# Two of the four gather-and-scatter blocks of each expert pair placed between chunks of the gate-and-up product

### What does this kernel compute?

```python
def moe_ffn(h, w_router, router_bias, w_gate, w_up, w_down, ws_gate, ws_up, ws_down):
    ...
    def expert_block(args):
        e, tok, wr = args
        xb = h[tok]
        y = (jax.nn.silu(xb @ w_gate[e]) * (xb @ w_up[e])) @ w_down[e]
        return y * wr[:, None].astype(h.dtype)

    ys = lax.map(expert_block, (block_e, row_tok.reshape(NB, EXPERT_BLOCK), row_w.reshape(NB, EXPERT_BLOCK)))
    routed = jax.ops.segment_sum(ys.reshape(R, D), row_tok, num_segments=N)
    shared = (jax.nn.silu(h @ ws_gate) * (h @ ws_up)) @ ws_down
    return routed + shared
```

### Which lines change?

On TensorE the first and second block of each pair move from behind the whole gate-and-up product to behind its second and third chunk; the third stays behind the fourth chunk. The waits ahead of the first block move with it. ScalarE and VectorE take their copies and additions for these two blocks ahead of the activation, and VectorE makes the pick matrix right behind the last gather copy.

```diff
@@ TensorE, in the chunk loop and behind it
                         mi.then_inc(ex["gu_free"], 1)
-
-                    pe.wait_ge(ex["zero"], b * 3 + 3)
-                    pe.wait_ge(ex["y_split"], it * 4 + START)
-                    pe.wait_ge(ex["pt_ok"], it + START)
-                    if half == 0:
-                        pe.wait_ge(ex["pick_ok"], b * (QUADS + 2) + (four * 2 + (u // 2 + 2)))
-                    for j in range(3):
-                        gather_block(4 * half + j, j, pair * 2 + (4 + j // 2))
-                        scatter(pair, (2 * j, 2 * j + 1))
+                        if c == 1:
+                            pe.wait_ge(ex["zero"], b * 3 + 3)
+                            pe.wait_ge(ex["y_split"], it * 4 + START)
+                            pe.wait_ge(ex["pt_ok"], it + START)
+                            if half == 0:
+                                pe.wait_ge(ex["pick_ok"], b * (QUADS + 2) + (four * 2 + (u // 2 + 2)))
+                        if c > 0:
+                            gather_block(4 * half + c - 1, c - 1, pair * 2 + (4 + (c - 1) // 2))
+                            scatter(pair, (2 * c - 2, 2 * c - 1))
                     pe.wait_ge(ex["a_ok"], it + 1 + START)
@@ ScalarE
+                    gathered(buf, 4 * half, pair * 4 + 8)
                     act.wait_ge(ex["gu_free"], it * 4 + 4 + START)
                     nc.scalar.activation(eth[:, :], bank[3][:, 0:FE], ACT.Tanh, scale=0.5).then_inc(ex["th_ok"], 1)
-                    for j in (0, 2):
-                        gathered(buf, 4 * half + j, pair * 4 + (8 + j))
+                    gathered(buf, 4 * half + 2, pair * 4 + 10)
@@ VectorE
+                    dve.wait_ge(ex["acc_ok"], b * (8 * PAIRS + 8) + pair * 8 + START)
+                    add_out(pair, (0, 1))
+                    gathered(buf, 4 * half + 1, pair * 4 + 9)
+                    add_out(pair, (2, 3))
                     dve.wait_ge(ex["th_ok"], it + 1)
...
-                    dve.wait_ge(ex["acc_ok"], b * (8 * PAIRS + 8) + pair * 8 + START)
-                    add_out(pair, (0, 1))
-                    gathered(buf, 4 * half + 1, pair * 4 + 9)
-                    add_out(pair, (2, 3, 4, 5))
+                    add_out(pair, (4, 5))
                     gathered(buf, 4 * half + 3, pair * 4 + 11)
                     add_out(pair, (6, 7))
+                    if half == 1:
+                        choose(four * 2 + (u // 2 + 2))
...
                     weigh(pair + 1)
-                    if half == 1:
-                        choose(four * 2 + (u // 2 + 2))
```

### Where does the old version spend its time?

The page is one execution under the profiler, slowest core; times in us unless marked ns, Lnnn a source line. Parts: engine busy times, 40 slices in busy tenths (PEclk is TensorE's granted clock), DMA queues, the critical chain, the costliest instruction groups (busy, mean ns, idle before and its releaser), DMA issues.

```text
span 2340.1 us, 32829 instructions
## 1 busy us (share of the span) xinstructions
PE 2240.4 (96%) x12790; PEld 1624.9 (69%) x12790; DVE 1185.8 (51%) x1428; ACT 681.7 (29%) x728; POOL 46.1 (2%) x36
## 2 busy tenths in 40 slices
PE   7999999999979999999999779999999999999995
PEld 7999999998968888888887754444444444444442
DVE  5356576666664554454555753344444433333335
ACT  4333434333333343434333401111111111111111
POOL 0000000001020000000000100000000000000000
PEclk9999999999989999999999789999999999999997
DMA  7444434444435555555668159999999999999994
GB/s 259 148 165 145 165 132 159 143 148 146 145 126 178 189 192 197 182 195 195 224 229 331 54 216 415 427 429 427 429 428 428 429 428 428 429 428 429 429 428 186
DMA packets 61450, 635.27 MB, mean 271 GB/s; under 512 B 7344, under 2 KB 7472, under 8 KB 9152
## 3 DMA queue, kind: packets, MB, share of 16 engines
q1 hardware_dynamic: 58896, 618.91, 66.6%
q10 hardware_dynamic: 1728, 10.49, 1.1%
q0 software_dynamic: 752, 4.75, 0.5%
HBM read 632.02 MB, written 2.10 MB: 271 GB/s over the span
## 4 chain that ended last, share of the span: by engine, by line
PE 78%; DMA 13%; DVE 6%; ACT 2%; issue 1%; DVEq 0%; SPq 0%; ACTq 0%
PE bank L270 26%; PE bank L252 19%; PE bank L791 14%; DMA wgu<-wgu 12%; PE bank L825 6%; PE bank L760 4%; PE bank L770 4%; PE bank L496 3%; DVE wlo L1087 2%; ACT whi L853 1%; DMA raw<-units 1%; DVE cv L1195 1%; PE bank L732 0%; DVE bns L1419 0%; DVE kk L1338 0%
## 5 line engine op out<-in xcount | busy, mean ns | idle before, releaser
L1087 DVE TENSOR_TENSOR wlo<-raw,whi 128x2048 fp32r<-128x2048 f32 x204 | 472.5, 2317 | 458.4 <-ACT whi L853 456.8
L853 ACT ACTIVATE whi<-raw 128x2048 fp32r<-128x2048 f32 x204 | 390.2, 1913 | 503.1 <-PE bank L270 368.2
L791 PE MATMUL bank<-wgu,xg 128*64 128x512 f32 x2048 | 447.6, 593 | 4.0 <-DMA wgu<-wgu 2.8
L791 PEld LDWEIGHTS bank<-wgu,xg 128*64 128x64 f32 x2048 | 146.1, 137 | 299.5 <-issue 285.6
L252 PE MATMUL bank<-xhi,whi 128*128 128x256 f32 x896 | 261.4, 292 | 8.1 <-DVE wlo L1087 8.1
L252 PE MATMUL bank<-xlo,whi 128*128 128x256 f32 x896 | 254.0, 283 | 0.0
L252 PE MATMUL bank<-xhi,wlo 128*128 128x256 f32 x896 | 253.9, 283 | 0.0
L825 PE MATMUL bank<-wd,eactT 128*64 128x512 f32 x1024 | 226.8, 595 | 0.0
L270 PE MATMUL bank<-whi,xhi 128*128 128x512 f32 x512 | 201.1, 393 | 9.6 <-DVE yT L1346 9.6
L1588 DVE SCALAR_TENSOR_TENSOR eact<-eth,bank 128x256 f32<-128x256 f32 x32 | 13.5, 422 | 376.4 <-ACT eth L1060 376.4
L270 PE MATMUL bank<-whi,xlo 128*128 128x512 f32 x512 | 200.2, 391 | 0.0
(11 more groups left out here) (333 smaller groups left out, 3390.1 us busy)
## 6 DMA issues: line engine op xcount, KB each, us to landing
wgu<-wgu SPq DMA_DIRECT2D x124, 2048.0 KB, 21.1
raw<-units SPq DMA_DIRECT2D x210, 1024.0 KB, 4.8
wd<-wd SPq DMA_DIRECT2D x64, 2048.0 KB, 17.0
wgu<-wgu ACTq DMA_DIRECT2D x4, 2048.0 KB, 10.6
h<-xtok POOLq DMA_DIRECT2D x2, 1024.0 KB, 7.8
out<-acc SPq DMA_DIRECT2D x4, 512.0 KB, 2.6
poolmix<-poolm ACTq DMA_DIRECT2D x4, 256.0 KB, 4.2
poolwt<-poolw ACTq DMA_DIRECT2D x4, 256.0 KB, 4.4
```

Of the source, the lines that this page charges most:

```text
L791: mi = nc.tensor.matmul(bank[3][CAP * j:CAP * j + CAP, :], buf[:, 4 * c + k, CAP * (2 * half + j):CAP * (2 * half + j + 1)], wgu_t[c][:, j ...
L853: nc.scalar.activation(whi[u % SPLIT][:, :], raw[u % RAW][:, :], ACT.Copy).then_inc(hi_done, 1)
L1087: V.tensor_tensor(wlo[u % SPLIT][:, :], raw[u % RAW][:, :], whi[u % SPLIT][:, :].bitcast(f32), ALU.subtract).then_inc(lo_done, 1)
```

### How fast was the old version?

| what | value |
|---|---|
| median of 3 runs | 2338.77 us (2336.5 to 2340.32) |
| profiled execution, its own time | 2341.88 us |
| its span in the trace | 2340.1 us |
| TensorE matmul busy | 96% |
| VectorE busy | 51% |
| ScalarE busy | 29% |
| moved from 1600 to 1900 us | 428 GB/s, 16 DMA engines busy throughout |

### What happened to the run time?

The edit cost 0.81% of the run time.

The kernel became slower: 2357.3 us median (2356.2 to 2357.59) against 2339.55 us (2336.5 to 2340.57), a ratio of 1.0081 with a 95% interval of 1.0065 to 1.0097.

A forecast was written before the change was run, and what follows sets the result against it. TensorE and the weight stream were taken as nearly equal limits. Extra switches of 0.4 to 0.7 us per pair add 13 to 22 us, 5.6 only filling waiting, with 3 saved at the end: about 8 slower, 2347 us, range 2335 to 2357.

The forecast's parts named there:

- Direction and bound: Expert loop: TensorE paces up to about 1900 us, then the weight stream (29.37 us); no work removed; 0.58 chance of slower.
- The way into a block: On TensorE, switching from the gate-and-up product to a block costs 0.20 us, with two more such switches per pair.
- The way back: On TensorE, each of two added switches from a block back to the product costs an estimated 0 to 0.15 us.
- 5.6 of waiting for weights: Near the loop's end TensorE already waits 5.6 us for weights, so that much added switch time only fills waiting.
- The 3 us saved at the end: Two fewer blocks remain after the last weight chunk lands, saving 3 us once at the end, not per pair.
- The other way: Several waits ahead of the first block, not the switch, cost 0.20 us; new entries cost almost nothing, giving 2336 us.

### Why was the prediction right in direction and too small?

The main cause: TensorE's gate-and-up product is broken into three pieces per pair instead of one, and each extra break costs about 0.35 us, 0.20 going into a block and 0.15 coming back. Two more breaks make 0.72 us a pair in the trace (the time from one pair to the next, the period, is 29.60 us against 28.88), 23.0 us over 32 pairs. With both moved blocks together in one break the period was 29.27 us; with the other engines' new order but TensorE's old order the time was unchanged (ratio 1.0003).

**Direction and bound: right.** The prediction said that TensorE and the weight stream set the pace almost equally, that the change removes no work, and that extra switches lie on TensorE's path. TensorE's chain has no transfer left in it after the change.

**The way into a block, 0.20 us: right.** The 0.20 was read from the first gather behind the product, 1.15 us against 0.95. All three gathers behind a piece of the product took 1.14 to 1.15.

**The way back: the step that failed.** The way back from a block to the product was put at "0 to 0.15 each"; it was 0.15 each, the top of the estimate (a chunk's share of the product takes 3.58 us behind a block and 3.43 within the product). That made 0.70 us of breaks, where the prediction had 0.4 to 0.7. The prediction then gave 13 to 22 us, took off 5.6 of waiting for weights, which leaves 7 to 16, and settled on about 8. It does not say how: either the way back counts for almost nothing, or it has its middle value and 3 us saved at the end are taken off as well (17.5 - 5.6 - 3 = 8.9). Either way the way back got less than it cost, and the full 0.15 alone would have given about 17. Yet its own rows held the figure. The down product also follows matmuls of another kind, and the prediction read its 7.02 us as 0.2 beyond 32 steps of 0.213. A step of the product is 13.73 / 64 = 0.2145 us, so the excess is 0.16, the price of one way back. With 0.72 a pair the same sum gives 17.4 us and about 2357 us, the measured time.

**The 3 us saved at the end: never there.** The saving, from fewer blocks behind the last chunk's arrival, supposed that the weight stream still sets the end. With a period of 29.60 us TensorE is slower than the stream's 29.37, and no wait for weights is left.

**The other way, that several semaphore waits ahead of the first block and not the switch cost the 0.20, for 2336 us: refuted.** The first moved block sits behind up to five waits, the second and the block after the last chunk behind one, and all pay the same (their gathers take 1.14 to 1.15 us). Matmuls of the product's own kind put between two chunks, behind a wait, took just their 1.72 us.

**The mechanism.** Matmuls put in behind the second and third chunk that changed only the width of the stationary (64 to 128 columns, float32 kept) cost 0.20 + 0.15 us for in and back beyond their work; ones that changed the number format to float32r at 64 columns 0.15 + 0.15; a change of both 0.20 + 0.15. From the scatter (float32r) to the transposes (of float32 tiles), both of 128 columns, there is no such price: the transposes start 0.23 us after the last scatter matmul, the scatter's own distance. So the runs show what an edge of the 64-column product costs; why is open. At a paying edge the weight loads start with their matmul and not ahead of it, and they last about as long as the edge costs (0.19 us at 128 columns, 0.13 at 64), which points to one exposed load per edge but was not tested. The page "TensorEngine Tiling (Array Packing)" of the Trainium skill, section "Key Properties", says that changing the tiling mode, and not just the tile, drains TensorE. The insert that changed the width alone fits this, with 0.35 us for in and back, though no trace here shows the drain itself; the page names no number, and it does not speak of the number format, for which the float32r insert paid as well, though that one also stayed on one half of the array.

### What carries over to other kernels?

Where TensorE is the limit or within a few per cent of it, keep a run of matmuls with a narrow stationary together: each stretch of another kind put into the 64-column product cost about 0.35 us here, and 64 such stretches made 23 us. Price both edges of a switch, and read the price from places where the kernel already switches, with the step that the same kind of matmul has elsewhere. When two limits lie 2% apart, check the new period against the other limit first: 5.6 us of the extra work were free only because TensorE had waited that long for weights.

### What did the runs show of the hardware that was not expected?

Next to the 64-column product, changing only the stationary width cost as much as changing width and number format (0.35 us), and changing only the format at 64 columns nearly as much (0.30). From the float32r scatter to the transposes of float32 tiles, both of 128 columns, the trace shows no cost (0.23 us, the scatter's own distance). A met semaphore wait and another output bank inside a stretch of matmuls cost nothing that the trace can show: 1.72 us for eight matmul records of 0.2145.
